# Projection jobs laid whole into the attention slots of a hybrid decoder layer

**Profile.** The page is one execution under the profiler, slowest core; times in us unless marked ns, Lnnn a source line. Parts: engine busy times, 40 slices in busy tenths (PEclk is TensorE's granted clock), DMA queues, the critical chain, the costliest instruction groups (busy, mean ns, idle before and its releaser), DMA issues.

```text
span 1111.0 us, 17862 instructions; the slowest of 8 cores (1104.1 to 1111.0 us)
## 1 busy us (share of the span) xinstructions
PE 1036.3 (93%) x5490; PEld 501.3 (45%) x5490; DVE 619.3 (56%) x969; ACT 534.2 (48%) x709; POOL 156.8 (14%) x193
## 2 busy tenths in 40 slices
PE   4977999999899999899889999999999999999995
PEld 2443545454444454575334444444444444444442
DVE  2665456325431335686953646565656565656587
ACT  5533456566766668567894652222222222222243
POOL 1111033002300201654431210000000000000023
PEclk9997999999999999999899999999999999999999
DMA  8986344224412213433384222222222222222024
GB/s 281 298 231 183 96 132 130 93 69 133 128 34 54 62 48 101 138 91 96 97 278 157 95 77 65 89 68 84 73 80 77 75 79 74 84 69 76 1 118 186
DMA packets 58090, 122.23 MB, mean 110 GB/s; under 512 B 7152, under 2 KB 24176, under 8 KB 57456
## 3 DMA queue, kind: packets, MB, share of 16 engines
q1 hardware_dynamic: 57712, 121.05, 34.9%
q10 hardware_dynamic: 288, 0.06, 0.0%
HBM read 103.65 MB, written 17.37 MB: 109 GB/s over the span
## 4 chain that ended last, share of the span: by engine, by line
PE 78%; DVE 6%; issue 5%; ACT 4%; DMA 3%; SPq 2%; POOL 1%; DVEq 0%; ACTq 0%; POOLq 0%
PE ps_JB L749 19%; PE ps_SA L768 18%; PE ps_JB L644 9%; PE ps_SA L583 9%; PE ps_OB L606 7%; PE ps_SA L725 4%; PE ps_JB L639 3%; ACT sb_BIG L858 2%; PE ps_JB L606 2%; DMA sb_BIG<-x_loc 1%; DVE sb_BIG L1287 1%; PE ps_TB L617 1%; PE ps_JB L681 1%; PE ps_JB L682 1%; DMA sb_BIG<-wtap 1%
## 5 line engine op out<-in xcount | busy, mean ns | idle before, releaser
L858 ACT ACTIVATE sb_BIG<-ps_SA 128x1024 bf16<-128x1024 f32 (+1 forms) x288 | 278.7, 998 | 93.3 <-PE ps_SA L583 67.5
L768 PE MATMUL ps_SA<-sb_BIG 128*128 128x512 bf16 x1024 | 227.6, 379 | 3.6 <-DVE sb_BIG L1287 1.8
L749 PE MATMUL ps_JB<-sb_BIG 128*128 128x512 bf16 x1024 | 227.0, 379 | 0.9 <-ACT sb_BIG L901 0.9
L901 ACT ACTIVATE sb_BIG<-ps_JB 128x512 f32<-128x512 f32 x128 | 76.1, 596 | 299.3 <-PE ps_JB L749 298.2
L583 PE MATMUL ps_SA<-sb_BIG 80*128 80x512 bf16 (+3 forms) x640 | 177.2, 358 | 24.1 <-ACT sb_BIG L858 12.3
L1287 DVE TENSOR_TENSOR sb_BIG<-ps_SA,sb_BIG 128x1024 f32<-128x1024 f32 x128 | 156.7, 1224 | 53.3 <-PE ps_SA L768 53.1
L768 PEld LDWEIGHTS ps_SA<-sb_BIG 128*128 128x128 bf16 x1024 | 96.7, 98 | 129.0 <-issue 23.4
L749 PEld LDWEIGHTS ps_JB<-sb_BIG 128*128 128x128 bf16 x1024 | 100.0, 98 | 121.6 <-issue 1.8
L1237 DVE TENSOR_TENSOR sb_BIG<-sb_BIG 128x512 bf16<-128x512 f32 x128 | 88.4, 692 | 116.6 <-ACT sb_BIG L901 116.5
L606 PE MATMUL ps_OB<-sb_BIG 128*128 128x512 bf16 (+3 forms) x512 | 133.4, 351 | 8.4 <-DVE sb_BIG L1191 8.1
L644 PE MATMUL ps_JB<-sb_BIG 128*128 128x512 bf16 x544 | 136.4, 385 | 0.0
(11 more groups left out here) (135 smaller groups left out, 963.2 us busy)
## 6 DMA issues: line engine op xcount, KB each, us to landing
sb_BIG<-w_m SPq DMA_DIRECT2D x32, 1024.0 KB, 5.2
sb_BIG<-x_loc SPq DMA_DIRECT2D x48, 512.0 KB, 5.6
sb_BIG<-w_in SPq DMA_DIRECT2D x10, 1024.0 KB, 14.1
y<-sb_BIG SPq DMA_DIRECT2D x15, 512.0 KB, 2.7
sb_BIG<-r_scratch SPq DMA_DIRECT2D x16, 256.0 KB, 4.2
sb_BIG<-k_scratch SPq DMA_DIRECT2D x8, 512.0 KB, 4.7
sb_BIG<-wtap SPq DMA_DIRECT2D x8, 512.0 KB, 6.0
sb_BIG<-w_out SPq DMA_DIRECT2D x8, 512.0 KB, 5.4
```

Source lines behind the costliest of these rows:

```text
L749: ins = pe.matmul(JB[ft % 2][:], lhsT=W1B[fb % 2][:, k, ft * 128:(ft + 1) * 128], rhs=HN[:, k, 512 * tc:512 * (tc + 1)], start=(k == 0), s ...
L768: ins = pe.matmul(SA[ti % 2][:, half * 512:(half + 1) * 512], lhsT=FF[:, ii % 2, ft, 128 * ti:128 * (ti + 1)], rhs=W2B[:, fb % 2, ft, half ...
L858: a_exp.on(act.activation(out=PTb[:, wi % 3, 0:w], in_=SA[wi % 2][:, 0:w], func=AF.Exp, scale=0.125))
L901: a_rl.on(act.activation(out=rl[:, ft % 2, :], in_=JB[ft % 2][:], func=AF.Relu))
```

**Starting point.**

- median of 3 runs: 1112.67 us
- the profiled execution, its span: 1112.53 us, 1111.0 us
- TensorE (PE) busy: 1036.3 us, 93%
- DVE busy: 619.3 us, 56%
- ScalarE (ACT) busy: 534.2 us, 48%
- first and last score matmul of attention: 88.8 us, 586.1 us
- chain that ended last, TensorE's share: 78%

**Reference program.**

```python
xn = rms_norm(x, g_mix_norm)                     # (4, 4096, 1024)
q, k, v, u = split(xn @ w_in)                    # 512, 512, 512, 1024 columns
attn = moba_attention(rope(q), rope(k), v)       # 8 heads x 64; own block of 256 (causal)
                                                 # and the top 3 past blocks by q . mean(k)
conv = swish(layer_norm(causal_dwconv31(a * sigmoid(g))))   # a, g = split(u + b_glu)
h = x + concat([attn, conv]) @ w_out
h = h + square(relu(rms_norm(h) @ w_mlp_in)) @ w_mlp_out    # 1024 -> 4096 -> 1024
y = rms_norm(h)
```

**Modification.** Every group of the list is spread over the slots of the chunk before, at half-group steps; an item lies at its group's first or second half-step. The second half of a job ("job") now lies at the first half-step, where its first half ("jp") lies. Its eight matmuls thus run one after the other in one slot, and its eviction comes with that slot. The change holds for the jobs of chunks 1 to 3 (in the slots of chunks 0 to 2); the jobs of chunk 0 are laid by hand and stay as they are.

```diff
             span = s1 - s0 - (1 if c == 1 else 4)
             for n, items in enumerate(G):
                 for item in items:
-                    half = 0 if item[0] in ("jp", "tr", "sc", "sq") else 1
+                    half = 0 if item[0] in ("jp", "job", "tr", "sc", "sq") else 1
                     slots[s0 + (2 * n + half) * span // (2 * len(G))][1].append(item)
```

**Estimate beforehand.** TensorE was taken to bound the stretch, with no slack to absorb new waits: 18 us of waits plus up to 5 us for Squares, taken as 20 us in all, gave 1133 us, range 1122 to 1141.

**Outcome.** Change in run time: +2.5%.

The kernel became slower: 1141.29 us (three runs, 1138.42 to 1144.89) against 1112.2 us (four runs), a ratio of 1.0253 with an interval of 1.0211 to 1.0295.

A forecast was written before the change was run, and what follows sets the result against it.

The forecast's parts named there:

- ScalarE's queue: In attention slots: a job that ScalarE evicts, followed by a slot without a job, costs TensorE about 0.67 us.
- chunk 0, whose slots stay full: Slots under chunk 0: they stay full of projection work, so the change costs nothing there.
- The count: Under chunks 1 and 2: net 27 more waits of 0.67 us, 18 us.
- The Square: About five of the slots after such jobs hold a Square, now behind the eviction, 1.05 us each: up to 5 us more.
- ScalarE's part: Waits behind ScalarE's evictions under chunks 1 and 2: 18 us, plus up to 5 us for Squares, taken as 20 us.
- The step from 23 to 20: Allowance for waits that coincide with existing ones or hit short units: 20 us taken in all.
- The head copies: Other side: earlier evictions remove waits for head copies, ScalarE's lead hides its own; near 1107 us, 0.03 for over 0.2% faster.

**Why the prediction was right about the cause and short on the size.**

The main cause: with the whole job in one slot, its eviction moves half a step ahead in the in-order queues of ScalarE and DVE, and stands there, waiting for the job, ahead of the exponential, which frees the buffer for the next scores, or the head copy (the copy of a finished head out of its PSUM bank) that TensorE needs next. With the eight matmuls of each job still together, but every eviction back at its old place, the kernel took 1110.58 us, against 1141.29 us with the change and 1112.53 us for the kernel before, measured in the same rounds as the 1110.58. The loss is entirely one of where the evictions stand. The grouping of the matmuls cost nothing; it even gave 0.16% (interval 0.04 to 0.28%).

- **ScalarE's queue: right.** The prediction said that a job which ScalarE evicts, followed by a slot (the stretch of one attention unit) without a job, costs TensorE 0.67 us. Such a pair after the change lost 0.67 us (score matmuls due at 363.21 us, begun at 363.88). In the stretch that changed (from the first exponential of chunk 1 to the first of chunk 3, 256.0 us before and 285.5 us after on core 3, the core read) the waits for exponentials rose from 6 to 27 and their idle time from 4.0 to 17.7 us. Moving only ScalarE's evictions back brought 18.5 us. As the prediction had it, the slots under chunk 1 and 2 alone paid: chunk 0, whose slots stay full, took 81.8 us before and 81.9 after.
- **The count: right for the pairs, too high for the waits.** The prediction took 27 more such pairs, each a wait of 0.67 us, for 18 us without the Squares. The order of the jobs does give 27 more, 30 in place of 3. But on the core read 24 of the 30 ended in a wait for an exponential, 21 more than before: at 0.67 us each 14 us.
- **The Square: right.** ScalarE's Square for the RMSNorm of the rows to come, 1.05 us, was to add up to 5 us, standing behind the eviction in five such slots. With the Squares put ahead of the evictions the idle time at these five fell by 5.0 us (the longest from 1.7 to 0.8 us), and the kernel took 1135.13 us in place of 1141.29. So ScalarE's part, 23 us by the terms of the sum and 20 us as taken, measured about 18.5 us. The step from 23 to 20 was a guess at waits that would not come; six of the 30 did not.
- **The head copies: wrong in sign.** This is the step that failed. The prediction followed ScalarE's queue alone, put DVE's at nothing, and named the waits for head copies only as something that earlier evictions might relieve. They were made worse: DVE, too, takes the eviction earlier, so that the copy which frees the output bank stands behind a wait for the job, three instructions of eviction, a copy and a scaling. TensorE's waits for it rose from 6.8 to 12.7 us. This term was missing from the sum. With ScalarE's evictions put back and DVE's left early, the kernel still took 1122.81 us, 12.2 us more than with both put back. With whole jobs only where DVE evicts, it took 1119.98 us, 7.5 us more than before.
- **The clock was not in the sum.** Behind the waits of 2.5 to 3.2 us for head copies the granted clock fell to 0.50 (1.2 GHz, from 2.4) for 3.4 us each. That makes four falls in the stretch, on the core read, where there was one. Three more, at half the work each, are an estimated 3 x 1.7 = 5 us, beside the 5.9 us of waits.

So the forecast of 1133 us was short by 8 us of the 29, and the measured 1141.29 us lies at the very end of its range of 1122 to 1141, 0.3 us past it. ScalarE's part was sized nearly right, 20 us for 18.5, and DVE's 12 us, waits and clock, was left out. Together the two come to 31 us and not to 29, because they are counted down to 1110.58 us, below the kernel before. The 12 us divide about evenly: between the two kernels that differ only in DVE's evictions, over all eight cores, the waits for head copies explain 6.1 us of the stretch and the lower clock an estimated 5.5 us, of 11.2 us. What stays open is whether the falls of the clock come from the waits: both rose in the mean of the cores, but no run took a head copy's wait away and kept the fall, or the other way round.

The Trainium skill, in "PSUM — Partial Sum Buffer", section "Engine vs sequencer instructions", says that the queues of ScalarE and VectorE are strictly first in, first out. The rows agree: with scores ready, ScalarE stood 1.70 us before an eviction whose job was not done.

**What to carry to other kernels.**

When filler work for one engine is moved within a software pipeline, look at the queues of the engines that finish it: an item placed there before its input is ready blocks everything behind it. Let the producer run as early as it likes, and place the consumer's instruction a step later, behind the work on the critical path. Here that is the difference between 2.5% slower and 0.16% faster, with the same order on TensorE. And check the slots without filler work: here a lead of one exponential hid the wait for a job only where the next slot was full.

**What was not expected of the hardware.**

TensorE's waits of 2.53 to 3.20 us for head copies cost more than themselves. On core 3, in chunks 1 and 2 of attention after the change, there were four, and with each the granted clock went to 0.50 for 3.4 us; the fall began between 0.3 us before TensorE started again and 1.5 us after it. The value product there took up to 1.01 us in place of 0.59, eight projection matmuls 2.62 us in place of 1.89. The Trainium skill, "TensorE: Matmul & The Clock Gate", section "What's actually happening", states two clock levels, 1.2 and 2.4 GHz, set by how busy TensorE has been; the 0.50 and 1.00 of the rows agree.

The waits alone do not say where the clock falls. On core 3 none of the 27 waits for exponentials, of up to 1.7 us, was followed by a fall. On cores 1 and 6 it fell behind one of 1.60 us, and on core 0 two waits of over 2.5 us for head copies passed without a fall. So the cores of one run differ: in these chunks they spent 6.8 to 20.5 us at the lower level after the change and at most 3.4 us before. The slowest core after the change had the 20.5 us, took 288.1 us for the two chunks where the others took 283.5 to 285.5, and was not the slowest before.
